# Two down tiles loaded into free gate slots and split before the fifth inner product, two token rows loaded between the last token tiles

## The chip, the cores and the metric

The program runs on the 8 cores of one Trainium2 chip. All cores run the same instructions, each for its own 128 of the 1024 tokens; they don't exchange data. The time is the device time of one execution in microseconds, which the slowest core sets. Each core has TensorE (PE, matrix products), VectorE (DVE), ScalarE (ACT), GpSimd (POOL) and SyncE (SP), which here only issues transfers. Each engine works through its own queue in order and waits there for semaphores of the others.

## The reference

One layer, x is 1024 x 1024 in float32:

```
h    = rmsnorm(x); proj = h @ w_in            # columns: conv a, conv gate, pool, q, k, v
mix  = concat(conformer_conv, multiscale_pool, stick_breaking_attention)
x    = x + mix @ w_out
h2   = rmsnorm(x)
val, gate = split(h2 @ ffn_up)                # 2816 columns each
gate = gelu(causal_dwconv(gate))              # width 3
x    = x + (val * gate) @ ffn_down
out  = rmsnorm(x)
```

## The kernel before

**Splitting.** The large products are made of three float32r products: each operand is split into a high part (ScalarE copies it into float32r) and a low part (raw minus high, on VectorE or GpSimd). A product then is high x high, high x low and low x high. A low part so always follows its high part, and TensorE needs both.

**Start.** Every core makes keys for all 1024 tokens. Their transposed input comes in 16 tiles `x_raw` (8 row blocks k, for two halves of the tokens), the key weights in 8 tiles `wk_raw`. Token tiles have 6 buffers. SP (`load_x`, line 351) loads them in the order 0, 8, 1 to 7, 9 to 15 and waits, from the seventh on, until the buffer's tile before is split (`x_low`). Behind the last of them SP issues `load_rows` (line 362): the same tokens as 8 row tiles `xn`, 512 KB each, whose squares ScalarE sums for the first norm. Then `vecs`, and in turn own-column weights `own_w` (512 KB) and value weights `w_raw` (256 KB). ScalarE squares rows 0 to 3 behind the high part of token tile 15, VectorE makes the scales from them (`row_scale`, line 1133), TensorE spreads them over a row (line 561, first pair "x2" in its timeline), after four rows of the third bank of the second half of the keys. The second half's products, of the first of four banks, are the first that need tiles 9 to 15.

VectorE's queue is then: keys of the first half, `row_scale(1)`, the low parts of value-weight tiles 8 to 12 (the fifth lies in `w_raw_c`), and only then `keys_out(1)` (line 1148), whose first step copies the second scale row `rstd_row` out of the bank. TensorE makes the own-column products (line 593): ten tiles of 16 instructions; before the fourth it waits for that copy (`row_read`).

**The FFN** at the end of the program. The 2816 hidden columns are 22 tiles of 128, in `NG = 6` groups of `GRP = 4` (the last, group 5, has tiles 20 and 21). A group needs its value weights (`val_raw`, 2 MB), gate weights (`gate_w`, one slot of 8 for a tile, tile f in slot f % 8) and down weights (`down_raw`, 4 buffers, tile f in f % 4). For each group TensorE makes the value product, two gate pairs (L761), the transposes of the value rows (L790), then `down(f)` for its tiles: six products each, three for each half of the output. Gate tiles 16 to 21 lie in slots 0 to 5, so slots 6 and 7 are free once the eighth gate pair is read.

ScalarE makes the high parts (`down_high`, L1038), the GELU (L1045), `val_out` (L1052), `inner_high` (L1059). VectorE makes the low parts of the first `DOWN_V = 3` down tiles of a group (`down_low`, L1295), GpSimd that of the fourth (L512), and VectorE the inner product gate x value (`inner_out`: L1302, then its low part L1305, which waits for ScalarE's high part). Down tiles 20 and 21 have their parts in the columns of `val_hi` and `val_lo` that group 5's narrower value product leaves free. In group 4 VectorE's order is: taps of the last gate pair, low part of 16, inner product, low parts of 17 and 18, then 20 and 21, then the inner product of group 5. SP loads 20 and 21 into the buffers of 16 and 17 when these are split (`wait_down_low`, line 291). Behind the last `down` of group 4 TensorE waits for `inner_low` of group 5, the parts of 20 and 21, and makes 12 products; then comes the final norm.

## Time and profile before

| | |
|---|---|
| median of the timed runs (2, 276.49 to 276.69) | 276.59 us |
| the profiled execution | 278.42 us |
| its span, first to last instruction, core 6 | 276.3 us |
| spans of cores 0 to 7 | 270.8, 273.1, 270.3, 273.2, 274.3, 270.6, 276.3, 270.5 us |
| busy on core 6: PE, DVE, ACT, POOL | 95%, 68%, 52%, 16% |
| share of the chain that ended last: PE, DVE, issue, ACT, DMA | 85%, 6%, 3%, 3%, 2% |
| L512, GpSimd's down low part | 5 times, mean 2840 ns |
| L523 down_hi x inner_hi, one product | 40 times, mean 408 ns |

A profile line names the engine, the line of the kernel, the operation, output <- input with shapes, the count, and the time. Starts are in us from the start of the core's span. "[1.64 <-DVE ...]" is how long the engine was idle before, and whose work ended that. In the chain, "issue" is time in which the engine waited for nothing that the profile shows. PEclk is TensorE's granted clock as a share of 2.4 GHz. The products are pipelined: their recorded times overlap.

### The profile page before, as it was taken

The numbers are of one execution on the slowest core, as the hardware profiler recorded it, in microseconds if no ns is written. First come the engines' busy times: TensorE is split into PE (matmuls) and PEld (weight loads), VectorE is DVE, ScalarE is ACT, GpSimd is POOL, SyncE is SP. The second block draws the span as 40 slices with busy tenths as digits, with TensorE's granted clock in tenths as the row PEclk, the third lists the DMA queues.
The fourth block names the chain that finished last, engine by engine and source line by source line (L and its number), as shares of the span: only waits on it lengthen the run. The fifth ranks groups of instructions, "written<-read, shape, count | busy, mean of one in ns | idle before, by whom it ended". The sixth has DMA issues, their size and how long they took to land.

```text
span 276.3 us, 4206 instructions; the slowest of 8 cores (270.3 to 276.3 us)
## 1 busy us (share of the span) xinstructions
PE 263.3 (95%) x1658; PEld 228.5 (83%) x1658; DVE 187.8 (68%) x313; ACT 142.3 (52%) x224; POOL 42.9 (16%) x49
## 2 busy tenths in 40 slices
PE   7899999959999999999999999999999999999971
PEld 7688888959987777878889999888888988999850
DVE  1765417746969999995200459498787997879763
ACT  3756466616006566748530653481764456536543
POOL 1104400717063000000000030012003040040220
PEclk9999999997999999999999999999999999999998
DMA  5997999998102423111299699999999999680302
GB/s 127 296 259 224 264 282 300 343 303 271 39 0 78 152 76 139 38 64 65 78 278 353 226 329 355 327 329 268 318 345 283 323 346 344 227 285 21 120 33 76
DMA packets 18915, 59.29 MB, mean 215 GB/s; under 512 B 2000, under 2 KB 4432, under 8 KB 18256
## 3 DMA queue, kind: packets, MB, share of 16 engines
q1 hardware_dynamic: 18608, 58.75, 66.2%
q8 instruction: 13, 0.21, 0.3%
q10 hardware_dynamic: 288, 0.27, 0.3%
q14 instruction: 6, 0.05, 0.1%
HBM read 58.49 MB, written 0.52 MB: 214 GB/s over the span
## 4 chain that ended last, share of the span: by engine, by line
PE 85%; DVE 6%; issue 3%; ACT 3%; DMA 2%; SPq 0%; ACTq 0%; DVEq 0%
PE psum L523 33%; PE psum L529 16%; PE psum L761 12%; PE psum L593 8%; PE psum L732 5%; PE psum L651 3%; PE psum L692 3%; PE psum L625 2%; DMA x_raw<-in_xT 2%; DVE val_lo L1249 2%; DVE down_lo L1295 2%; DVE val_lo L1295 1%; PE psum L790 1%; PE psum L637 1%; ACT down_hi L1038 1%
## 5 line engine op out<-in xcount | busy, mean ns | idle before, releaser
L1249 DVE TENSOR_TENSOR val_lo<-val_raw,val_hi 128x1024 fp32r<-128x1024 f32 (+1 forms) x24 | 26.0, 1132 | 25.7 <-ACT val_hi L1014 25.7
L761 PE MATMUL psum<-x1g,gate_w 128*128 128x130 f32 x352 | 41.3, 275 | 0.0
L761 PEld LDWEIGHTS psum<-x1g,gate_w 128*128 128x128 f32 x352 | 40.6, 191 | 0.5
L512 POOL TENSOR_TENSOR down_lo<-down_raw_b,down_hi 128x1024 fp32r<-128x1024 f32 x5 | 14.2, 2840 | 84.7 <-ACT down_hi L1038 84.7
L529 PE MATMUL psum<-x_hi,w_hi 128*128 128x512 f32 x64 | 24.6, 391 | 1.6 <-ACT x_hi L865 1.6
L523 PE MATMUL psum<-w_hi,x_hi 128*128 128x512 f32 x64 | 26.1, 408 | 0.0
L523 PE MATMUL psum<-w_hi,x_lo 128*128 128x512 f32 x64 | 25.0, 391 | 0.0
L523 PE MATMUL psum<-w_lo,x_hi 128*128 128x512 f32 x64 | 25.0, 390 | 0.0
L529 PE MATMUL psum<-x_lo,w_hi 128*128 128x512 f32 x64 | 24.9, 390 | 0.0
L529 PE MATMUL psum<-x_hi,w_lo 128*128 128x512 f32 x64 | 24.9, 389 | 0.0
L593 PE MATMUL psum<-xog,own_w 128*128 128x160 f32 (+2 forms) x160 | 22.0, 301 | 2.9 <-issue 2.9
L593 PEld LDWEIGHTS psum<-xog,own_w 128*128 128x128 f32 x160 | 21.7, 202 | 3.3 <-issue 3.1
L1014 ACT ACTIVATE val_hi<-val_raw 128x1024 fp32r<-128x1024 f32 (+1 forms) x24 | 21.6, 977 | 0.0
L1223 DVE TENSOR_TENSOR_SCAN keep<-keep 128x1024 f32<-128x1024 f32 (+1 forms) x9 | 20.3, 2254 | 0.0
L1181 DVE SCALAR_TENSOR_TENSOR acc<-conv_u,vecs,acc 128x130 f32<-128x130 f32 x58 | 19.4, 398 | 0.0
L1045 ACT ACTIVATE hidden<-hidden 128x256 f32<-128x256 f32 x11 | 4.6, 418 | 27.1 <-DVE hidden L1286 27.0
L523 PE MATMUL psum<-val_hi,x_hi 128*128 128x512 f32 (+1 forms) x48 | 18.5, 386 | 0.0
L1115 DVE SCALAR_TENSOR_TENSOR x_lo<-x_raw,gains,x_hi 128x512 fp32r<-128x512 f32 x16 | 12.5, 805 | 8.5 <-ACT x_hi L865 8.4
L523 PE MATMUL psum<-val_hi,x_lo 128*128 128x512 f32 (+1 forms) x48 | 18.0, 376 | 0.0
L523 PE MATMUL psum<-val_lo,x_hi 128*128 128x512 f32 (+1 forms) x48 | 18.0, 375 | 0.0
L523 PE MATMUL psum<-down_hi,inner_hi 128*128 128x512 f32 x40 | 16.3, 408 | 0.1
L865 ACT ACTIVATE x_hi<-x_raw,gains 128x512 fp32r<-128x512 f32 x16 | 11.3, 724 | 9.3 <-DMA x_raw<-in_xT 9.3
(173 smaller groups left out, 526.1 us busy)
## 6 DMA issues: line engine op xcount, KB each, us to landing
gate_w<-in_gate_w SPq DMA_DIRECT2D x22, 512.0 KB, 13.2
val_raw<-in_val_w SPq DMA_DIRECT2D x5, 2048.0 KB, 12.3
down_raw_a<-in_down_w SPq DMA_DIRECT2D x12, 512.0 KB, 5.3
own_w<-in_own_w SPq DMA_DIRECT2D x10, 512.0 KB, 17.0
down_raw_b<-in_down_w SPq DMA_DIRECT2D x10, 512.0 KB, 6.6
x_raw<-in_xT SPq DMA_DIRECT2D x16, 256.0 KB, 8.0
wout<-in_wout SPq DMA_DIRECT2D x6, 512.0 KB, 12.4
wk_raw<-in_wk SPq DMA_DIRECT2D x8, 256.0 KB, 8.0
```

Source lines behind the costliest of these rows:

```text
L512: tt(down_part(1, f), quarters(down_raw[f % 4]), down_part(0, f).bitcast(F32), ALU.subtract).then_inc(s["down_low_p"], 1)
L523: ins = mm(dst, lhs[a], rhs[b], start=(first and n == 0), stop=(last and n == 2), **check)
L529: return mm(bank[PAIRS * h + c].rearrange("p (t n) -> p t n", n=P), (w_hi, w_lo)[a][:, k, c * P:(c + 1) * P], (x_hi, x_lo)[b][:, HT * h:HT ...
L593: ins = mm(bank[own_bank(j)][:, 0:TAIL - t0], own_w[:, j % OWN_SLOTS, k, :], xog[:, k, t0:], start=(k == 0), stop=(k == KT - 1))
L732: ins = mm(bank[j // 2][:, (j % 2) * 256:(j % 2) * 256 + EXT], out_weights(n, j), mixT[:, k, :], start=(n == 0 and j % 2 == 0), stop=(n == ...
L761: ins = mm(bank[4 + m % 2][:, i * 256:i * 256 + EXT], gate_w[:, (f + i) % TT, k, :], x1g[:, k, :], start=(k == 0 and i == 0), stop=(k == K ...
L865: A(x_hi[:, HT * h:HT * (h + 1), k, :], x_raw[:, at % X_SLOTS, :].rearrange("p (t n) -> p t n", n=P), ACT.Copy, scale=gains[:, 0, k:k + 1] ...
L1014: A(val_hi[:, k, 0:n], val_raw[:, g % 2, k, 0:n], ACT.Copy).then_inc(s["val_high"], 1)
L1115: stt(x_lo[:, tiles, k, :], x_raw[:, X_POS[n] % X_SLOTS, :].rearrange("p (t n) -> p t n", n=P), gains[:, 0, k:k + 1], x_hi[:, tiles, k, :] ...
L1181: ins = stt(total, rows, w, total, ALU.mult, ALU.add)
L1223: own.done(nc.vector.tensor_tensor_scan(back, back, back, 1.0, ALU.mult, ALU.bypass))
L1249: tt(val_lo[:, k, 0:n], val_raw[:, g % 2, k, 0:n], val_hi[:, k, 0:n].bitcast(F32), ALU.subtract).then_inc(s["val_low"], 1)
```

## The change

Three things change, and the semaphore counts with them.

1. SP issues row tile 0 before token tile 14 and row tile 1 before token tile 15. Row tiles 2 to 7 follow as before.
2. SP issues down tiles 20 and 21 in the fourth group's turn (g = 3), behind gate tiles 20 and 21, into gate slots 6 and 7. Their wait for a split of 16 and 17 is gone. They count on the gate slots' semaphores.
3. ScalarE makes the high parts of 20 and 21 before `inner_high(4)` and before those of 18 and 19. The low part of 20 passes from VectorE to GpSimd, ahead of 19's; VectorE keeps 21's.

```diff
+LAST = GRP * (NG - 1)
+LAST_SLOT = 6
+DOWN_ORDER = list(range(LAST - 2)) + [LAST, LAST + 1, LAST - 2, LAST - 1]
...
+        def wait_down_high(eng, f):
+            eng.wait_ge(s["down_high"], DOWN_ORDER.index(f) + 1)
+        def down_rows(f):
+            if f < LAST:
+                return down_raw[f % 4]
+            return gate_w[:, LAST_SLOT + f - LAST].rearrange("p k n -> p (k n)")
...
             for n in range(KT + 1, 2 * KT):
+                if n >= 2 * KT - 2:
+                    load_rows(n - 2 * KT + 2)
                 load_x(n)
-            for t in range(TT):
+            for t in range(2, TT):
                 load_rows(t)
...
-            for g in range(NG):
+            for g in range(NG - 1):
                 for f in group_tiles(g):
                     load_down(f)
...
+                if g == NG - 3:
+                    for f in group_tiles(NG - 1):
+                        slot = LAST_SLOT + f - LAST
+                        load("gate", slot, down_rows(f), io["down_w"][f])
...
-            for g in range(NG):
-                for f in group_tiles(g)[DOWN_V:]:
-                    pool.wait_ge(s["down_high"], f + 1)
-                    tt(down_part(1, f), quarters(down_raw[f % 4]), down_part(0, f).bitcast(F32),
-                       ALU.subtract).then_inc(s["down_low_p"], 1)
+            for g in range(NG - 2):
+                down_low(GRP * g + DOWN_V)
+            down_low(LAST)
+            down_low(LAST - 1)
...
                     down_high(g, slice(0, 2))
                     gelu(2 * g + 2)
+                    down_high(g + 1)
                     inner_high(g)
                     down_high(g, slice(2, GRP))
                     val_out(g + 1)
-                    down_high(g + 1)
...
-            down_low(NG - 1)
+            down_low(NG - 1, slice(1, 2))
             inner_out(NG - 1)
```

SP's queue at the start, before: `consts`, the last seven token tiles, the row tiles (`xn_a` is 0 to 3, `xn_b` 4 to 7), and the weights behind them.

```order
L340 DMA consts<-in_consts 128x384
L340 DMA x_raw<-in_xT 128x512 x7
L340 DMA xn_a<-in_xn 128x1024 x4
L340 DMA xn_b<-in_xn 128x1024 x4
L340 DMA vecs<-in_vecs 128x421
L340 DMA own_w<-in_own_w 128x1024
L340 DMA w_raw<-in_wv 128x512
```

The same place in the changed kernel:

```order
L369 DMA consts<-in_consts 128x384
L369 DMA x_raw<-in_xT 128x512 x5
L369 DMA xn_a<-in_xn 128x1024
L369 DMA x_raw<-in_xT 128x512
L369 DMA xn_a<-in_xn 128x1024
L369 DMA x_raw<-in_xT 128x512
L369 DMA xn_a<-in_xn 128x1024 x2
L369 DMA xn_b<-in_xn 128x1024 x4
L369 DMA vecs<-in_vecs 128x421
```

Two row tiles now stand between the last three token tiles; the rest keeps its order.

ScalarE's queue in the tail, before, from the value rows' high parts of group 5 on (`hidden` is the GELU, `down_hi` the high parts of 16 and 17, then 18 and 19, `val_hi<-down_raw_a` those of 20 and 21):

```order
L1014 ACTIVATE val_hi<-val_raw 128x2x256 x4
L1045 ACTIVATE hidden<-hidden 128x256
L1038 ACTIVATE down_hi<-down_raw_a 128x1024 x2
L1045 ACTIVATE hidden<-hidden 128x256
L1059 ACTIVATE inner_hi<-inner 128x512
L1038 ACTIVATE down_hi<-down_raw_b 128x1024 x2
L1052 ACTIVATE val_rows<-psum,rstd_col 128x256
L1038 ACTIVATE val_hi<-down_raw_a 128x4x256 x2
L851 ACT_TABLE_LOAD
```

And in the changed kernel:

```order
L1053 ACTIVATE val_hi<-val_raw 128x2x256 x4
L1084 ACTIVATE hidden<-hidden 128x256
L1077 ACTIVATE down_hi<-down_raw_a 128x1024 x2
L1084 ACTIVATE hidden<-hidden 128x256
L1077 ACTIVATE val_hi<-gate_w 128x4x256 x2
L1098 ACTIVATE inner_hi<-inner 128x512
L1077 ACTIVATE down_hi<-down_raw_b 128x1024 x2
L1091 ACTIVATE val_rows<-psum,rstd_col 128x256
L890 ACT_TABLE_LOAD
```

The pair for 20 and 21 went from behind `val_out` to ahead of `inner_high`.

VectorE's queue in the tail, before (tile 16, the inner product and its low part, tiles 17 and 18, tiles 20 and 21, the last inner product):

```order
L1295 TENSOR_TENSOR down_lo<-down_raw_a,down_hi 128x1024
L1302 TENSOR_TENSOR inner<-psum,hidden 128x512
L1305 TENSOR_TENSOR inner_lo<-inner,inner_hi 128x512
L1295 TENSOR_TENSOR down_lo<-down_raw_a,down_hi 128x1024
L1295 TENSOR_TENSOR down_lo<-down_raw_b,down_hi 128x1024
L1295 TENSOR_TENSOR val_lo<-down_raw_a,val_hi 128x4x256 x2
L1302 TENSOR_TENSOR inner<-psum,hidden 128x256
```

And in the changed kernel:

```order
L1334 TENSOR_TENSOR down_lo<-down_raw_a,down_hi 128x1024
L1341 TENSOR_TENSOR inner<-psum,hidden 128x512
L1344 TENSOR_TENSOR inner_lo<-inner,inner_hi 128x512
L1334 TENSOR_TENSOR down_lo<-down_raw_a,down_hi 128x1024
L1334 TENSOR_TENSOR down_lo<-down_raw_b,down_hi 128x1024
L1334 TENSOR_TENSOR val_lo<-gate_w,val_hi 128x4x256
L1341 TENSOR_TENSOR inner<-psum,hidden 128x256
```

One of the two `val_lo` rows is gone. GpSimd's queue, which ended with five `down_lo` rows, now ends with four, one `val_lo<-gate_w,val_hi` (tile 20) and the fifth `down_lo` (tile 19).

## Rows read from the trace of the kernel before

**Rows 1.** Spans and granted clock of the cores (us, clock)

```profile
core 4: 274.3 us, clock 0.991
...
core 6: 276.3 us, clock 0.991
```

**Rows 2.** Chain that ended last, core 6: start us, us, what

```profile
7.96 35.70 PE psum L529 x156
...
59.31 2.89 issue
62.20 15.18 PE psum L593 x112
```

**Rows 3.** Chain that ended last, core 1

```profile
58.75 1.82 issue
60.57 13.50 PE psum L593 x112
```

**Rows 4.** Timeline, core 6, DVE: start us, us, operation, [idle before]

```profile
60.81 0.69 DVE L1108 TENSOR_TENSOR w_lo<-w_raw_c,w_hi 128x512 fp32r<-128x512 f32 x1 [2.76 <-ACT w_hi L859]
61.42 0.68 DVE L1151 COPY rstd_row<-psum 128x512 f32<-128x512 f32 x1
```

**Rows 5.** Timeline, core 6, ACT, 16 to 70 us

```profile
30.82 0.72 ACT L865 ACTIVATE x_hi<-x_raw,gains 128x512 fp32r<-128x512 f32 x1 [2.44 <-DMA x_raw<-in_xT]
...
60.14 0.63 ACT L859 ACTIVATE w_hi<-w_raw_c 128x512 fp32r<-128x512 f32 x1 [2.82 <-DMA w_raw_c<-in_wv]
```

**Rows 6.** Timeline, core 6, SP's DMA issues

```profile
12.82 13.35 SPq L340 DMA_DIRECT2D x_raw<-in_xT  x7
```

**Rows 7.** Core 6 by stretch: busy of engines, PEclk, DMA share, GB/s

```profile
24.00:26.00 2.00, 2.00 (x10) 1.68 (x9) 1.01 (x3) 1.69 (x3) 1.61 (x2) 1.00 0.75 249
26.00:28.00 2.00, 2.00 (x10) 1.65 (x10) 2.00 (x3) 2.00 (x4) 2.00 (x4) 1.00 0.27 66
60.00:65.00 5.00, 2.80 (x14) 2.83 (x15) 3.78 (x6) 2.77 (x5) 1.44 (x2) 0.81 1.02 323
```

**Rows 8.** Timeline, core 6, PE, last stretch

```profile
262.87 0.48 PE L523 MATMUL psum<-down_hi,inner_hi 128*128 128x512 f32 x1
...
265.52 0.39 PE L523 MATMUL psum<-down_hi,inner_lo 128*128 128x512 f32 x1
267.55 0.50 PE L523 MATMUL psum<-val_hi,inner_hi 128*128 128x512 f32 x1 [1.64 <-DVE inner_lo L1305]
```

**Rows 9.** Timeline, core 6, ACT, last stretch

```profile
255.32 0.42 ACT L1045 ACTIVATE hidden<-hidden 128x256 f32<-128x256 f32 x1
...
258.57 2.00 ACT L1038 ACTIVATE down_hi<-down_raw_b 128x1024 fp32r<-128x1024 f32 x2
```

**Rows 10.** Timeline, core 6, DVE, last stretch

```profile
258.69 0.69 DVE L1305 TENSOR_TENSOR inner_lo<-inner,inner_hi 128x512 fp32r<-128x512 f32 x1 [0.70 <-ACT inner_hi L1059]
259.30 1.22 DVE L1295 TENSOR_TENSOR down_lo<-down_raw_a,down_hi 128x1024 fp32r<-128x1024 f32 x1
260.44 1.22 DVE L1295 TENSOR_TENSOR down_lo<-down_raw_b,down_hi 128x1024 fp32r<-128x1024 f32 x1
261.90 4.31 DVE L1295 TENSOR_TENSOR val_lo<-down_raw_a,val_hi 128x1024 fp32r<-128x1024 f32 x2 [0.24 <-ACT val_hi L1038]
```

**Rows 11.** Timeline, core 6, POOL, its first and last split

```profile
185.53 2.45 POOL L512 TENSOR_TENSOR down_lo<-down_raw_b,down_hi 128x1024 fp32r<-128x1024 f32 x1 [20.51 <-ACT down_hi L1038]
...
260.64 3.27 POOL L512 TENSOR_TENSOR down_lo<-down_raw_b,down_hi 128x1024 fp32r<-128x1024 f32 x1 [14.88 <-ACT down_hi L1038]
```

**Rows 12.** Line 1295 alone, core 6, 250 to 270 us: ns min/median/max

```profile
L1295 DVE TENSOR_TENSOR val_lo<-down_raw_a,val_hi x2: 1226/2164/3101, 261.9 to 265.0; 128x1024 fp32r<-128x1024 f32 x2
```

**Rows 13.** Timeline, core 6, DVE, first group's third split

```profile
185.67 3.40 DVE L1295 TENSOR_TENSOR down_lo<-down_raw_b,down_hi 128x1024 fp32r<-128x1024 f32 x1
```

**Rows 14.** Timeline, core 4, PE, first product of the last group

```profile
264.40 0.50 PE L523 MATMUL psum<-val_hi,inner_hi 128*128 128x512 f32 x1 [1.82 <-DVE inner_lo L1305]
```

**Rows 15.** Core 4 by stretch, columns as in rows 7

```profile
266.00:268.00 2.00, 2.00 (x7) 1.51 (x5) 0.75 (x2) 0.69 (x2) 0.00 (x0) 0.50 0.00 0
```

More of the change, by code:

```diff
@@ L289, in wait_side_bank, with wait_down_rows @@
                 eng.wait_ge(s["z_read"], HEADS)
+        def wait_down_high(eng, f):
[4 more added lines that the diff above has]
+            return gate_w[:, LAST_SLOT + f - LAST].rearrange("p k n -> p (k n)")
+        def wait_down_rows(eng, f):
+            if f < LAST:
+                eng.wait_ge(dma["down"][f % 4], 16 * (f // 4 + 1))
+            else:
+                slot = LAST_SLOT + f - LAST
+                eng.wait_ge(dma["gate"][slot], 16 * ((FT - 1 - slot) // TT + 2))
         def wait_down_low(eng, f):
             g, n = divmod(f, GRP)
[L294 removed]
+            if f == LAST:
+                eng.wait_ge(s["down_low_p"], NG - 1)
+            elif f > LAST:
+                eng.wait_ge(s["down_low_v"], DOWN_V * (NG - 1) + f - LAST)
+            elif n < DOWN_V:
                 eng.wait_ge(s["down_low_v"], DOWN_V * g + n + 1)
+            elif g == NG - 2:
+                eng.wait_ge(s["down_low_p"], NG)
             else:
[L297 removed]
+                eng.wait_ge(s["down_low_p"], g + 1)
         def key_bank(b):
@@ L1030, in down_high @@
                 for f in group_tiles(g)[tiles]:
-                    act.wait_ge(dma["down"][f % 4], 16 * (f // 4 + 1))
+                    wait_down_rows(act, f)
                     if f < GRP:
```

15 lines of the change are left out of this document (9 added, 6 removed).

## The prediction

> **What bounds the kernel now.** I read the cores' spans first, then the chain that ended last, then each engine's timeline around the two places where TensorE stands still. The execution is as long as its slowest core: core 6, 276.3 us, with core 4 next at 274.3 [rows 1]. In its chain TensorE's products follow one another almost throughout. What is not a product is an idle stretch in the first third, a stretch where another engine carries the chain while TensorE works on, and an idle stretch before the last group.
>
> The first idle stretch is 2.89 us from 59.31, between the third and the fourth own-column tile. The 112 products behind it take 15.18 us [rows 2]. On core 1 the idle is 1.82 us and the same 112 products take 13.50 [rows 3]. The reader is to see two prices there: the idle time, and on core 6 another 15.18 - 13.50 = 1.68 us. What TensorE waits for is the copy of the scale row (`keys_out`), which VectorE starts at 61.42, right behind the low part of value-weight tile 12 at 60.81 [rows 4]. That low part waits for ScalarE's high part at 60.14, which waited 2.82 us for its transfer [rows 5]. So this idle time is a late transfer, seen through an in-order queue.
>
> Was the transfer queue full all the time before? SP issues the last seven token tiles between 12.82 and 26.17, each when a buffer comes free [rows 6]. The DMA engines' share is 0.75 from 24 to 26 us and 0.27 from 26 to 28. In the stretch with the idle time, 60 to 65 us, the granted clock is 0.81: for part of it the lower level, 1.2 GHz instead of 2.4, which is where the 1.68 us come from [rows 7].
>
> At the end TensorE's last product of tile 19 starts at 265.52 and the first of tile 20 at 267.55, with 1.64 us idle, put down to VectorE's low part of the inner product [rows 8]. From 262.87 to 265.52 there are eleven steps of a product, so 0.24 us each, and without a wait the next would start at 265.76. The wait costs 267.55 - 265.76 = 1.8 us, and the slower first product (0.50 against 0.39) about 0.1.
>
> **The change, part by part.** *Row loads between the token tiles.* Nothing is added: two loads of 512 KB leave SP before, instead of behind, tiles 14 and 15. They fill what the DMA engines leave idle from 24 to 28 us on core 6: 0.25 x 2 + 0.73 x 2 = 1.96 us [rows 7]. All that is queued behind comes that much earlier, if the queue stays full until tile 12's transfer, as its share near 1 suggests. The idle 2.89 becomes 0.93. The bounds: 0 (the transfers are slow for another reason) and 2.89 (all gone). I take 1.96, the measured idle time. What TensorE pays for the lower clock is not counted on the median, see below.
>
> What pays for it: tiles 14 and 15 stand behind 1 MB more. At 60 to 65 us the engines move 323 GB/s [rows 7], so at most 3.2 us. Tile 15's high part is made at 30.82 now [rows 5], 0.72 us long, and its low part takes VectorE another 1.0, an estimate. TensorE comes to it 33 products before the row-scale pair that ends the 156; at 35.70 / 156 = 0.229 us each [rows 2] that is 7.96 + 35.70 - 7.55 = 36.1. The slack is 3.6 us, so I cost it at nothing; without that cover it costs what exceeds it.
>
> *Tiles 20 and 21 through gate slots 6 and 7.* Two loads of 512 KB move from the tail, where they waited for a split, to the end of the fourth group's gate loads, far ahead of their use. They cost nothing there: the loads behind them in SP's queue wait for splits of the fourth group anyway, and the transfers are due only when tile 20 is split, behind the fifth group's first half.
>
> *The order of the splits.* ScalarE makes the high parts of 20 and 21 behind the GELU that starts at 255.32, so at about 255.64 and 256.60, each 1.0 us long as in the pair at 258.57 [rows 9]. It idles there now: its next work is the inner product's high part, which it finishes just ahead of VectorE's row at 258.69 [rows 10], some 0.4 us after the two copies would end. So they cost nothing. VectorE has one low part less to make. It falls to GpSimd, which now makes 20's, then 19's.
>
> Here the busy times alone mislead. VectorE's queue in the tail is: inner low at 258.69, tile 17 at 259.30, tile 18 at 260.44, tile 20 at 261.90 (the same rows). GpSimd starts tile 19 at 260.64 and takes 3.27 us [rows 11]. VectorE's low part of tile 20, started in the middle of that, takes 3.10 instead of 1.22 us [rows 12]: it ends 1.09 behind GpSimd's end at 263.91. In the first group GpSimd starts at 185.53 and takes 2.45 [rows 11]; VectorE's next split, at 185.67, takes 3.40 [rows 13]. So the two don't work on such rows at once. Who asks first has all of its instruction; the other stands. GpSimd takes about 2.25 us from when VectorE has let go.
>
> Now the new order, step by step on core 6. GpSimd starts tile 20 at 256.75 (ScalarE's end plus 0.07) and ends at about 259.15. VectorE's inner low, ready at 258.69, stands until then and ends near 259.7 instead of 259.38. TensorE comes to tile 16 twelve products before 262.87, at 260.0, so that is hidden. Tile 17 follows at 259.63 and ends at 260.85. But GpSimd asks for tile 19 at 260.64, as before, and tile 18 comes to VectorE's head only at about 260.77, not 260.44. GpSimd is first by 0.13 us. It runs to about 263.1, and tile 18's low part ends 1.09 later, at 264.2. TensorE wants tile 18 at 262.87 [rows 8]: a stall of 1.35 us and a slower first product. The last 12 + 12 products then run without a wait, as 21's low part and the inner product are ready by 266.6. The last group starts at 264.25 + 2.88 = 267.1 instead of 267.55. **Tail: 267.55 - 267.1, rounded to 0.4 us, with the saved slow first product 0.5.** The bounds are 0.4 and 1.9 (GpSimd not first).
>
> The Trainium skill, SBUF — State Buffer, section Who interferes with whom, has it that a VectorE instruction with two SBUF inputs and a GpSimd instruction that reads SBUF exclude each other for a whole instruction, and that issue order decides who blocks. The 3.10 us above agree. By that rule the tail gives 0.5 us; by busy times alone 1.9.
>
> **Sum.** Core 6, profiled: 276.3 - 1.96 - 1.68 (its clock, which core 1 kept with an idle of 1.82) - 0.5 = 272.2. The profiled execution took 278.42, that is 2.1 beyond its span, and stands 1.83 above the median of 276.59. Without core 6's 1.68 it would be 276.74, so I take the median to be without it and subtract it only once: 276.59 - 1.96 - 0.5 = **274.1 us**.
>
> **Rivals.** *A. VectorE gets tile 18 in first.* The margin is 0.13 us of two estimates. In the first group GpSimd's lead was 0.14 and it won, which speaks for my forecast; a GpSimd split that runs 0.2 shorter alone would turn it. Then the tail gives 1.9: 276.59 - 1.96 - 1.9 = 272.7.
>
> *B. The start gives nothing.* The transfers up to tile 12 may be bounded by something other than the idle 4 us, or another core is then the slowest. For it: the cores' idle times differ much (2.89 and 1.82) with the same program. 276.59 - 0.5 = 276.1.
>
> *C. Slower: the clock falls behind the moved stall.* On core 4 an idle of 1.82 us ahead of the last group [rows 14] was followed by a granted clock of 0.50 from 266 to 268 [rows 15], and six of its twelve products took 0.2 us longer. Now 24 products stand behind the stall. If the first six are again at full speed and 18 at 1.2 GHz, 3.6 us are added: 274.1 + 3.6 = 277.7. From 13 slow products on the kernel is slower than before. Against it: the stall of 1.35 us is shorter than either idle before the last group, 1.64 and 1.82.
>
> *D. Tile 15 is too late.* It needs more than 3.6 us; 1 MB is 3.2. If it happens a us or so is lost: about 275.
>
> **How the numbers follow.** Forecast 0.55, A 0.21, B 0.14, C 0.06, D 0.04. The likeliest gives 274.1; its own range, with 2.89 or 1 us taken from the start, is 273.2 to 275.1. From A with a full start (271.8) to B is 0.9 of the chance: 271.9 to 276.2. Two per cent, about what a measurement of this kernel can tell from no change, is 271.06 or less for faster, 282.1 or more for slower. Faster: only A with more than I count, 0.05. Slower: 0.01. Within: 0.94.
>
> **What would show it.** Right: token row tiles 0 and 1 squared without a wait behind tile 15; DMA share near 1 from 24 to 28; the high part of value tile 12 near 58.2 on core 6 and TensorE's idle there under 1 us, the clock full; GpSimd's splits of 20 and 19 near 256.75 and 260.64; VectorE's tile 18 some 3.4 us long; TensorE idle about 1.35 before tile 18 and not before tile 20. Wrong: tile 18's low part at 1.22 us (A), a share still low or tile 12 at 60 (B), a granted clock near 0.5 in the last 6 us (C), idle at 36 us (D).

## The result, and the profile after

| | before | after |
|---|---|---|
| first comparison, median | 276.87 us (10 runs; 276.66 without two at 307 and 309) | 273.78 us (11 runs) |
| ratio, with its 95% interval | | 0.990 [0.987, 0.993] |
| profiled execution, its span | 278.42, 276.3 us | 273.53, 271.3 us |
| GpSimd's down low part, mean of one | 2840 ns | 2680 ns |

The changed kernel takes 1.0% less: 2.7 us of the 276.59 shown ahead, and the median is 273.8 where 274.1 was predicted. By the bound of two per cent it is no change. In two later comparisons, on two chips, the ratio was 0.9929 [0.9896, 0.9962] and 0.9887 [0.9848, 0.9926]. Now and then cores of a die run at a lower clock for much of an execution; such executions are left out below, and of such a profile only the other cores are read.

The spans of the cores in the profiled execution after:

```profile
core 1: 271.1 us, clock 0.996
...
core 4: 271.3 us, clock 0.997
...
core 7: 271.0 us, clock 0.995
```

Before, cores 4 and 6 stood at 274.3 and 276.3 us with a mean clock of 0.991 [rows 1]. Now the eight lie between 269.1 and 271.3, and none is below 0.993. The slowest three are those whose first product with a token tile started latest, at 7.73 to 8.02 us; on the other five it was 6.02 to 7.52. The change doesn't touch that. Core 6 had 7.96 before and 6.02 now, so 1.94 us of its shorter span are not the change's.

**The start.** The stretches of core 6 that [rows 7] shows of before (us; busy of PE, PEld, DVE, ACT, POOL; PEclk, DMA share, GB/s):

```profile
24.00:26.00 2.00, 2.00 (x11) 1.65 (x10) 1.49 (x3) 1.62 (x3) 1.99 (x3) 1.00 0.97 282
26.00:28.00 2.00, 2.00 (x11) 1.65 (x10) 0.96 (x2) 0.33 (x2) 0.88 (x2) 1.00 1.01 383
60.00:65.00 5.00, 5.00 (x43) 5.00 (x43) 3.13 (x6) 2.45 (x6) 4.05 (x3) 1.00 0.96 271
```

ScalarE's timeline on core 6 (start, us, what, idle before):

```profile
29.74 0.72 ACT L904 ACTIVATE x_hi<-x_raw,gains 128x512 fp32r<-128x512 f32 x1 [1.25 <-DMA x_raw<-in_xT]
30.37 1.04 ACT L909 ACTIVATE xn_a<-xn_a 128x1024 f32<-128x1024 f32 x1
...
54.04 0.63 ACT L898 ACTIVATE w_hi<-w_raw_c 128x512 fp32r<-128x512 f32 x1 [1.76 <-DMA w_raw_c<-in_wv]
```

And the chain that ended last on core 6, where the own-column tiles were broken at 59.31 before, between the third and the fourth [rows 2]:

```profile
55.91 15.44 PE psum L632 x128
```

The DMA engines are busy from 24 to 28 us, 0.97 and 1.01 against 0.75 and 0.27. The first row tile is squared right behind token tile 15's high part. The high part of value-weight tile 12 is at 54.04 instead of 60.14, of which 1.94 us are core 6's earlier start. TensorE goes through the 128 products of eight own-column tiles without a pause, at the full clock. On all eight cores the share is 0.91 or more in both stretches, and the 128 products run without a pause.

Token tile 15 pays for it. On core 6 its high part is at 29.74 instead of 30.82, but that core also started 1.94 us earlier. On the other cores but core 3 it is 2.2 to 3.8 us later. Core 4, which started at nearly the same time in both (7.91 and 7.93), before and then after:

```profile
30.37 0.72 ACT L865 ACTIVATE x_hi<-x_raw,gains 128x512 fp32r<-128x512 f32 x1 [2.48 <-DMA x_raw<-in_xT]
```

```profile
32.88 0.72 ACT L904 ACTIVATE x_hi<-x_raw,gains 128x512 fp32r<-128x512 f32 x1 [2.15 <-DMA x_raw<-in_xT]
```

TensorE has no idle there on any core. Tile 12 differs by core too: in the median over the cores it came 2.6 us earlier, on cores 2 and 7 it came 1.4 and 0.2 us later.

**The tail.** TensorE on core 4 (L562 are the products of `down`, L829 two transposes between tiles 17 and 18):

```profile
258.00 0.39 PE L562 MATMUL psum<-down_hi,inner_lo 128*128 128x512 f32 x1
258.23 0.38 PE L829 MATMUL psum<-consts,val_rows 128*128 128x128 f32 x2
259.74 0.50 PE L562 MATMUL psum<-down_hi,inner_hi 128*128 128x512 f32 x1 [1.12 <-DVE down_lo L1334]
...
262.62 0.40 PE L562 MATMUL psum<-val_hi,inner_hi 128*128 128x512 f32 x1
...
265.19 0.40 PE L562 MATMUL psum<-val_hi,inner_lo 128*128 128x512 f32 x1
```

VectorE on core 4: the inner product's low part, the low parts of 17, 18 and 21.

```profile
254.19 1.02 DVE L1344 TENSOR_TENSOR inner_lo<-inner,inner_hi 128x512 fp32r<-128x512 f32 x1 [0.70 <-ACT inner_hi L1098]
255.14 1.21 DVE L1334 TENSOR_TENSOR down_lo<-down_raw_a,down_hi 128x1024 fp32r<-128x1024 f32 x1
256.27 3.41 DVE L1334 TENSOR_TENSOR down_lo<-down_raw_b,down_hi 128x1024 fp32r<-128x1024 f32 x1
259.61 1.21 DVE L1334 TENSOR_TENSOR val_lo<-gate_w,val_hi 128x1024 fp32r<-128x1024 f32 x1
```

GpSimd on core 4: the low parts of 20 and 19.

```profile
252.26 2.40 POOL L546 TENSOR_TENSOR val_lo<-gate_w,val_hi 128x1024 fp32r<-128x1024 f32 x1 [11.00 <-ACT val_hi L1077]
256.13 2.47 POOL L546 TENSOR_TENSOR down_lo<-down_raw_b,down_hi 128x1024 fp32r<-128x1024 f32 x1 [1.46 <-ACT down_hi L1077]
```

GpSimd asks for tile 19 at 256.13, VectorE for tile 18 at 256.27, 0.14 us later. VectorE's instruction takes 3.41 us and ends 1.08 behind GpSimd's. TensorE waits for it ahead of tile 18, idle for 1.12 us. The last group (262.62) follows tile 19 without a gap, where core 6 waited 1.64 us before [rows 8]. All eight cores show this: idle 1.11 to 1.12 ahead of tile 18, a lead of 0.12 to 0.14 us.

### The profile page after: what moved, and what is told of

The parts are those of the page before. It is cut to its first block, busy times and chain, and to the rows that moved or that the text cites. A ratio compares the mean times of both kernels' runs of the same rounds, so it can differ in the third digit from the quotient of the medians.

```text
span 271.3 us, 4206 instructions; the slowest of 8 cores (269.1 to 271.3 us)
## 1 busy us (share of the span) xinstructions
PE 262.3 (97%) x1658; PEld 227.7 (84%) x1658; DVE 186.2 (69%) x312; ACT 141.3 (52%) x224; POOL 44.1 (16%) x50
## 4 chain that ended last, share of the span: by engine, by line
PE 84%; DVE 6%; DMA 5%; ACT 2%; issue 2%; SPq 0%; ACTq 0%; DVEq 0%
PE psum L562 35%; PE psum L568 16%; PE psum L800 12%; PE psum L632 7%; DMA xo<-in_xT 3%; DVE down_lo L1334 3%; PE psum L690 3%; PE psum L731 3%; PE psum L664 2%; DMA x_raw<-in_xT 2%; PE psum L771 2%; DVE val_lo L1288 2%; PE psum L829 1%; DVE inner_lo L1344 1%; PE psum L676 1%
## 5 line engine op out<-in xcount | busy, mean ns | idle before, releaser
L562 PE MATMUL psum<-w_hi,x_hi 128*128 128x512 f32 x64 | 26.1, 408 | 0.0
L562 PE MATMUL psum<-w_hi,x_lo 128*128 128x512 f32 x64 | 25.1, 392 | 0.0
L546 POOL TENSOR_TENSOR down_lo<-down_raw_b,down_hi 128x1024 fp32r<-128x1024 f32 x5 | 13.4, 2680 | 71.3 <-ACT down_hi L1077 71.3
L562 PE MATMUL psum<-w_lo,x_hi 128*128 128x512 f32 x64 | 25.0, 390 | 0.0
L632 PEld LDWEIGHTS psum<-xog,own_w 128*128 128x128 f32 x160 | 20.0, 190 | 0.2
L632 PE MATMUL psum<-xog,own_w 128*128 128x160 f32 (+2 forms) x160 | 20.1, 287 | 0.0
L562 PE MATMUL psum<-val_hi,x_hi 128*128 128x512 f32 (+1 forms) x48 | 18.5, 386 | 0.0
L562 PE MATMUL psum<-val_hi,x_lo 128*128 128x512 f32 (+1 forms) x48 | 18.0, 376 | 0.0
L562 PE MATMUL psum<-val_lo,x_hi 128*128 128x512 f32 (+1 forms) x48 | 18.0, 376 | 0.0
L562 PE MATMUL psum<-down_hi,inner_hi 128*128 128x512 f32 x40 | 16.3, 408 | 1.2 <-DVE down_lo L1334 1.1
```

What stands on the lines that cost most here:

```text
L546: tt(down_part(1, f), quarters(down_rows(f)), down_part(0, f).bitcast(F32), ALU.subtract).then_inc(s["down_low_p"], 1)
L562: ins = mm(dst, lhs[a], rhs[b], start=(first and n == 0), stop=(last and n == 2), **check)
L632: ins = mm(bank[own_bank(j)][:, 0:TAIL - t0], own_w[:, j % OWN_SLOTS, k, :], xog[:, k, t0:], start=(k == 0), stop=(k == KT - 1))
```

## The experiments

They ran on three chips, which I call chip A, B and C (the rivals A to D of the prediction are something else), and e13 on a fourth. All kernels of one chip are compared with the kernel before on that chip. The changed kernel ran on B and C, its two parts singly on A alone, so that parts and whole are not set side by side on one chip. "Low clock" counts the executions of one core whose mean granted clock was 0.990 or less, of all core executions: such a core ran for some microseconds at 1.2 GHz. It is a rough count: cores 4 and 6 of the profile ahead fell for a stretch and stand at 0.991 [rows 1], and it doesn't tell a fall at the start from one in the tail. "Middle core" is the median span over the eight cores, then over the runs. The ratio is given with its interval.

| kernel (runs) | chip | median us | low clock | middle core | ratio to before |
|---|---|---|---|---|---|
| before (29) | A | 275.06 | 27 of 232 | 271.0 | |
| e1 row loads only (12) | A | 274.87 | 10 of 96 | 270.75 | 0.9975 [0.995, 1.0001] |
| e2 tail only (10) | A | 273.72 | 1 of 80 | 270.48 | 0.9973 [0.9941, 1.0006] |
| e3 tile 19 on VectorE (9) | A | 272.16 | 2 of 72 | 268.7 | 0.991 [0.9878, 0.9941] |
| e4 GpSimd waits for 18 (9) | A | 273.29 | 3 of 72 | 270.25 | 0.9958 [0.9927, 0.999] |
| before (20) | B | 275.29 | 22 of 160 | 271.05 | |
| e8 the changed kernel (8) | B | 273.32 | 0 of 64 | 270.15 | 0.9929 [0.9896, 0.9962] |
| e5 keys first (10) | B | 274.50 | 5 of 80 | 270.77 | 0.9981 [0.9962, 0.9999] |
| e9 e1, tail idle filled (9) | B | 273.66 | 1 of 72 | 270.7 | 0.9957 [0.9928, 0.9986] |
| e6 one row load (5) | B | 273.52 | 0 of 40 | 270.1 | 0.994 [0.9921, 0.9958] |
| before (8) | C | 277.01 | 14 of 64 | 272.23 | |
| e11 the changed kernel (6) | C | 274.02 | 0 of 48 | 270.38 | 0.9887 [0.9848, 0.9926] |
| e10 tile 19 on VectorE (6) | C | 272.10 | 0 of 48 | 269.12 | 0.9832 [0.9794, 0.9871] |
| e12 e10 with keys first, rows back (5) | C | 272.73 | 0 of 40 | 268.9 | 0.9866 [0.9813, 0.9919] |

**e1, the row loads alone.** The kernel before with part 1 of the change.

```diff
             for n in range(KT + 1, 2 * KT):
+                if n >= 2 * KT - 2:
+                    load_rows(n - 2 * KT + 2)
                 load_x(n)
-            for t in range(TT):
+            for t in range(2, TT):
                 load_rows(t)
```

> The kernel before with the two row tiles moved ahead of token tiles 14 and 15, and the tail untouched. My theory (the moved loads fill idle transfer time; what is behind them comes about 2 us earlier): TensorE idle before the fourth own-column tile under 0.5 us on every core (2.9 at most before), the high part of value tile 12 no later than 57 us, DMA share near 1 from 24 to 28 us; the tail waits 1.6 to 1.8 us before the last group as before. Time 2.0 to 2.6 us under the kernel before, 274.0 to 274.9. Rival (the start gives nothing, all of the gain is in the tail): idle times at the start as before, time within 0.5 us of the kernel before.

The absolute time was as expected (274.87), the distance to before was not: 0.25% of 275, 0.7 us, and by medians 0.2. The mechanism is there: no core is idle at the own columns. Why is it worth so little on this chip? One reason is that there was less to gain: in e2 below, with the row loads where they were, four cores are idle there, for 0.2 to 0.9 us. The other is in the tail. TensorE on core 1 of this kernel:

```profile
262.43 0.50 PE L525 MATMUL psum<-val_hi,inner_hi 128*128 128x512 f32 x1 [2.02 <-DVE inner_lo L1307]
...
266.55 0.49 PE L525 MATMUL psum<-val_hi,inner_lo 128*128 128x512 f32 x1
```

The same on core 0:

```profile
256.79 0.38 PE L792 MATMUL psum<-consts,val_rows 128*128 128x128 f32 x2
...
261.52 0.50 PE L525 MATMUL psum<-val_hi,inner_hi 128*128 128x512 f32 x1 [1.56 <-DVE inner_lo L1307]
...
264.17 0.40 PE L525 MATMUL psum<-val_hi,inner_lo 128*128 128x512 f32 x1
```

and core 1's stretch, whose PEclk is the last but two:

```profile
264.00:266.00 2.00, 2.00 (x6) 1.62 (x5) 0.63 (x2) 0.69 (x2) 0.00 (x0) 0.50 0.00 0
```

From the first product of the last group to its last it is 266.55 - 262.43 = 4.12 us on core 1 and 2.65 on core 0: 1.47 us more, with a granted clock of 0.50 and products that follow one another every 0.43 instead of 0.23 us. The profile has three such cores, 1, 3 and 4, with 2.0, 2.2 and 1.9 us idle before, and 1.5, 1.0 and 0.9 us lost behind it; the other five were idle for 1.6 and kept the clock. The expectation had 1.6 to 1.8 for all. The three differ from the five by a late transfer. On core 1 ScalarE waits for down tile 21, and VectorE's low part of it waits for ScalarE:

```profile
258.76 1.06 ACT L1040 ACTIVATE val_hi<-down_raw_a 128x1024 fp32r<-128x1024 f32 x1 [2.40 <-DMA down_raw_a<-in_down_w]
```

```profile
259.86 1.23 DVE L1297 TENSOR_TENSOR val_lo<-down_raw_a,val_hi 128x1024 fp32r<-128x1024 f32 x1 [0.36 <-ACT val_hi L1040]
```

VectorE is idle there for 0.52 and 0.21 us on cores 3 and 4, and hardly on the other five. So about 1.6 us of the tail's idle stand there with the collision of the low parts alone, and what is beyond them goes with tile 21's transfer, which SP can issue only when tile 17 is split.

The slowest core sets the time, and one slow core of eight is enough: in the timed runs 7 of 12 had one (median 275.05), 5 had none (273.39). For the kernel before on this chip it is 18 of 29 (275.33), and 11 (274.25). Among the runs without such a core the row loads gained 274.25 - 273.39 = 0.86 us. In the others they don't show, since another core is the slowest for another reason.

**e2, the tail alone.** The changed kernel with the row loads put back (the reverse of e1's diff).

> The kernel before with the tail part of the change alone (tiles 20 and 21 through the gate slots, split ahead of the inner product, GpSimd takes 20), the start as before. My theory (the stall only moves): TensorE idle 1.1 us before tile 18 and none before tile 20, VectorE's split of 18 takes 3.4 us, the last group starts 0.4 to 0.6 us earlier than without the part; time 0.3 to 0.7 us under the kernel before. The start's idle times are up to 2.9 us. Rival (the tail part gives its full 1.9 us and the start gives the rest): time 1.5 to 2 us under.

0.7 us by the ratio, 275.06 - 273.72 = 1.3 by medians, which is more than the 0.3 to 0.7 expected. The middle core gained 0.5, what was predicted for the tail, and the low clocks went from 27 of 232 to 1 of 80. ScalarE doesn't wait for tile 21's transfer on any core, as it did in e1. Seven cores show the stall of 1.12 to 1.14 us ahead of tile 18. Core 0 did on its own what rival A had described. Its VectorE:

```profile
256.30 1.21 DVE L1332 TENSOR_TENSOR down_lo<-down_raw_b,down_hi 128x1024 fp32r<-128x1024 f32 x1
257.43 3.41 DVE L1332 TENSOR_TENSOR val_lo<-gate_w,val_hi 128x1024 fp32r<-128x1024 f32 x1
```

its GpSimd:

```profile
256.43 3.33 POOL L544 TENSOR_TENSOR down_lo<-down_raw_b,down_hi 128x1024 fp32r<-128x1024 f32 x1 [1.74 <-ACT down_hi L1075]
```

and its TensorE:

```profile
258.52 0.38 PE L827 MATMUL psum<-consts,val_rows 128*128 128x128 f32 x2
...
262.19 0.50 PE L560 MATMUL psum<-val_hi,inner_hi 128*128 128x512 f32 x1 [0.49 <-DVE inner_lo L1342]
```

VectorE came with tile 18 by 0.13 us first, so 18 took 1.21 us and GpSimd's 19 took 3.33. But then VectorE's next, tile 21, stood behind GpSimd and took 3.41 us. From the transposes to the last group it is 262.19 - 258.52 = 3.67 us here, 4.39 in the changed kernel's core 4 and 4.73 in e1's core 0. So rival A is worth 1.06 us over the old tail, not the 1.9 I gave it: the collision moves on to the next low part.

**e3, tile 19 on VectorE.** The changed kernel; GpSimd makes only tile 20's low part in the tail.

```diff
-                eng.wait_ge(s["down_low_v"], DOWN_V * (NG - 1) + f - LAST)
-            elif n < DOWN_V:
-                eng.wait_ge(s["down_low_v"], DOWN_V * g + n + 1)
-            elif g == NG - 2:
-                eng.wait_ge(s["down_low_p"], NG)
+                eng.wait_ge(s["down_low_v"], DOWN_V * (NG - 1) + 1 + f - LAST)
+            elif n < DOWN_V or g == NG - 2:
+                eng.wait_ge(s["down_low_v"], DOWN_V * g + n + 1)
...
             down_low(LAST)
-            down_low(LAST - 1)
...
-                    down_low(g, slice(1, DOWN_V))
+                    down_low(g, slice(1, GRP))
...
             pe.wait_ge(s["inner_low"], NG)
+            wait_down_low(pe, LAST)
             wait_down_low(pe, FT - 1)
```

> The changed kernel with the low part of tile 19 made by VectorE too, behind 18 and ahead of 21; GpSimd then has only tile 20 in the tail. My theory (GpSimd's request for 19 at a moment when VectorE still holds 17 blocks 18): VectorE's splits of 17, 18, 19, 21 at 1.22 us each, one behind the other, no idle of TensorE before tile 18 and none or under 0.2 us before tile 20; 1.3 to 1.4 us under the changed kernel, about 272.4. Rival (tile 18 is late for another reason, its high part or its transfer): 18 stays late and the time is the changed kernel's or longer, as VectorE has more to do.

272.16, as the theory had it. VectorE on core 4:

```profile
255.86 2.35 DVE L1332 TENSOR_TENSOR down_lo<-down_raw_b,down_hi 128x1024 fp32r<-128x1024 f32 x2
258.13 1.21 DVE L1332 TENSOR_TENSOR val_lo<-gate_w,val_hi 128x1024 fp32r<-128x1024 f32 x1
```

and TensorE:

```profile
257.61 0.39 PE L559 MATMUL psum<-down_hi,inner_lo 128*128 128x512 f32 x1
...
257.97 0.48 PE L559 MATMUL psum<-down_hi,inner_hi 128*128 128x512 f32 x1
...
260.85 0.39 PE L559 MATMUL psum<-val_hi,inner_hi 128*128 128x512 f32 x1
```

Tiles 18 and 19 take VectorE 2.35 us together, less than tile 18 alone in the changed kernel, and nothing waits. From the last product of tile 17 to the first of 18 it is 0.36 us here and 259.74 - 258.00 = 1.74 in the changed kernel: the collision cost 1.38 us.

**e4, GpSimd waits for tile 18.** The changed kernel with one wait more on GpSimd.

```diff
             down_low(LAST)
+            pool.wait_ge(s["down_low_v"], DOWN_V * (NG - 1))
             down_low(LAST - 1)
```

> The changed kernel with one wait added: GpSimd begins tile 19 only when VectorE has finished 18. The work of each engine is the same. My theory: VectorE's split of 18 takes 1.22 us again and TensorE does not stand before tile 18; GpSimd runs 19 for about 2.4 us from then; VectorE's split of 21 now takes the blocked form, about 3.4 us, so that TensorE stands 0.7 to 1.1 us before the last group instead. Time 0 to 0.5 us under the changed kernel, 273.3 to 273.8. Rival (what counts is only how much both engines have to do, not who asks first): the split of 18 and the stall stay as in the changed kernel.

273.29: at the edge of the range, and with a middle core of 270.25 where the changed kernel has 270.15 and 270.38 on the other chips. It is not told apart from that kernel. The stall is gone from tile 18 and comes back six products later, ahead of tile 19, not ahead of the last group. TensorE on core 4:

```profile
259.70 0.51 PE L563 MATMUL psum<-down_hi,inner_hi 128*128 128x512 f32 x1 [0.91 <-POOL down_lo L546]
```

VectorE, with the low parts of 18, of 21, and of the last inner product:

```profile
255.05 1.21 DVE L1335 TENSOR_TENSOR down_lo<-down_raw_b,down_hi 128x1024 fp32r<-128x1024 f32 x1
256.19 1.21 DVE L1335 TENSOR_TENSOR val_lo<-gate_w,val_hi 128x1024 fp32r<-128x1024 f32 x1
...
258.38 1.55 DVE L1345 TENSOR_TENSOR inner_lo<-inner,inner_hi 128x256 fp32r<-128x256 f32 x1 [0.53 <-ACT inner_hi L1099]
```

and GpSimd, with 19:

```profile
256.34 3.30 POOL L546 TENSOR_TENSOR down_lo<-down_raw_b,down_hi 128x1024 fp32r<-128x1024 f32 x1 [2.90 <-DVE down_lo L1335]
```

Now GpSimd stands behind VectorE's 21, and behind GpSimd stands the small low part of the inner product: 1.55 us for what takes 0.42 alone on the changed kernel. In each of the three orders seen with tile 19 on GpSimd, one of VectorE's low parts pays: tile 18's in the changed kernel, tile 21's in e2's core 0, the inner product's here.

**e5, the keys first.** The kernel before, with no transfer moved: VectorE copies the scale row and makes the last keys ahead of the low part of value-weight tile 12.

```diff
-            for k in range(KT, KT + W_SLOTS):
+            for k in range(KT, KT + W_SLOTS - 1):
                 w_low(k)
             keys_out(1, ROW_BANK)
+            w_low(KT + W_SLOTS - 1)
```

> The kernel before with one line moved: on VectorE the copy of the scale row and the last keys (keys_out) stand ahead of the low part of value-weight tile 12 instead of behind it. No transfer moves. Theory (the start idle is a late transfer seen through VectorE's in-order queue): TensorE's idle of 0.9 to 2.9 us ahead of the fourth own-column tile is gone on every core though tile 12's transfer comes as late as before, and what TensorE pays shows later or not at all, when the values come to use tile 12; time as with the row loads moved, 274.4 to 275.0, the tail idle and its clock falls unchanged (about 6 runs in 10 with a core at 0.990 or less). Rival (something else ends that idle, the scale row itself or the keys are late): the idle stays, 275.1. Rival (the idle only moves to the values, since tile 12 is late there too): no idle at the own columns but one of 1 to 3 us where the values reach tile 12, 275.1.

274.50, and no core idle at the own columns or at the values: the theory. The low clocks stay, 5 of 80. In the profile tile 12 was late by less than in the one shown ahead (its high part starts between 54.56 and 57.66, against 54.89 and 60.14), so this alone would be weak; e12 below shows it with a tile that is late for certain.

**e6, one row load.** The changed kernel with row tile 0 ahead of token tile 14 and nothing ahead of 15.

```diff
-                if n >= 2 * KT - 2:
-                    load_rows(n - 2 * KT + 2)
+                if n == 2 * KT - 2:
+                    load_rows(0)
                 load_x(n)
-            for t in range(2, TT):
+            for t in range(1, TT):
```

> The changed kernel with one row load (tile 0) ahead of token tile 14 and none ahead of tile 15; the second stands behind the token tiles as before. Theory (what the row loads give is the idle of the DMA engines from 24 to 28 us, of which one load of 512 KB fills about 1.6 us): the share from 24 to 28 us falls a little under 1, tile 12 is up to 0.4 us later than in the changed kernel, TensorE's idle at the own columns stays at zero or is 0.1 to 0.5 us on a core or two; time the same within 0.2 us, 273.3 to 273.6. Rival (the second row load matters): the idle comes back at 0.5 to 1.5 us on several cores, 273.9 to 274.5. Rival (tile 15 was late by the second load): a first gain of up to 0.3 us.

273.52 against 273.32 of e8 on the same chip, with no idle at the own columns on any core. Core 0's stretches:

```profile
24.00:26.00 2.00, 2.00 (x11) 1.65 (x10) 1.25 (x3) 1.21 (x2) 1.15 (x2) 1.00 0.88 290
26.00:28.00 2.00, 2.00 (x11) 1.65 (x10) 1.92 (x3) 0.85 (x2) 1.00 (x2) 1.00 0.85 267
```

A little is left open there (mean over the cores 0.91 and 0.99), and the high part of tile 12 is not later: 53.9 us in the median over the cores, 54.4 in e8. The second row load ahead of a token tile gives nothing that these runs can tell, and tile 15's high part is about 1.6 us earlier without it (28.9 against 30.5 in the median over the cores, an estimate where ScalarE's rows of several tiles stand together).

**e8, the changed kernel on chip B.**

> The changed kernel itself, on the chip of the other experiments. Of the runs of the kernel before on this chip, 18 of 29 have at least one core with a mean granted clock of 0.990 or less; they have a median of 275.3 us, the other 11 one of 274.25. Theory: the change gives two things. It takes 0.5 us from every core's tail and the start idle from the cores that had one, so that the median of runs without such a core goes from 274.25 to about 273.4; and it makes the stall of 1.6 to 2.0 us ahead of the last group into one of 1.1 us, behind which the clock does not fall, so that hardly any run has such a core (under 1 in 8). Both together: median 273.2 to 273.7, 1.4 to 1.9 us under before. Rival, the parts as measured one by one add up without a shared term (0.25 of 0.9975 and 0.7 of 0.9973): 0.5 per cent, 273.7 to 273.9. Rival, the first comparison's ratio of 0.9901 holds on any chip: 272.4.

273.32, with no low clock in 64 core executions, and none in the 96 of the first comparison. By a bound of 0.991 there is one in each, in the slowest execution of each. The one here is the profiled core 4 (272.9 us), and it fell at the start, behind a wait of 1.82 us for the first token tile:

```profile
8.00:16.00 8.00, 7.93 (x28) 6.38 (x29) 6.29 (x10) 5.96 (x11) 1.21 (x1) 0.79 1.00 313
```

No profiled core of the changed kernel falls in the tail. The expectation was worked out for chip A, and the runs are on B. Of before's 20 runs here 13 had one, with a median of 275.64; the other 7 have 274.46. So of the 1.97 us between the medians 275.29 and 273.32, 0.83 are the low clocks (275.29 - 274.46) and 1.14 are the two parts of the change in runs without them. (By 0.991 it is 0.87 and 1.10.) The rival, that the parts of chip A simply add up to 0.5%, isn't told apart from the 0.7% here by the interval.

**e9, the tail idle filled.** The kernel of e1; before the last wait TensorE makes three products that nobody reads.

```diff
+            for _ in range(3):
+                mm(bank[5][:, 0:P], ones[:], ones[:], start=True, stop=True)
             pe.wait_ge(s["inner_low"], NG)
             wait_down_low(pe, FT - 1)
```

> The kernel before with the row loads moved (as e1_start_only), and three fp32 products of ones with ones into a free bank between the last product of tile 19 and the wait for the last inner product: 14 of these take 6.09 us at the program's start, so three take 1.3 us of the 1.6 to 2.0 us idle and the last group starts when it did. Theory (the granted clock falls in the last group because TensorE stood still for 1.6 to 2.2 us ahead of it; in e1_start_only 10 of 96 core executions had a mean clock of 0.990 or less, 7 of 12 runs had such a core, and those ran 275.05 against 273.39): hardly any such core, and the median falls from 274.87 to 273.4 to 273.8. Rival (the falls have nothing to do with that idle, they come from elsewhere or from the chip): again 5 to 8 runs of 12 with such a core, median 274.5 to 275.1. Rival (fillers delay the last group because they do not end in time): slower than e1_start_only by up to 0.5 us on the cores with the shortest idle.

273.66. TensorE on core 1:

```profile
259.07 0.83 PE L839 MATMUL psum<-ones 128*128 128x128 f32 x6
260.81 0.50 PE L525 MATMUL psum<-val_hi,inner_hi 128*128 128x512 f32 x1 [0.92 <-DVE inner_lo L1309]
```

Three fillers took 0.83 us, not the 1.3 I had expected, and left 0.9 to 1.5 us idle. That was enough: no core of the profile falls in the last group. Of 72 core executions one has a low clock, and that one is the profiled core 5, which fell at the start (its stretch from 8 to 16 us, behind a wait of 2.24 us for the first token tile):

```profile
8.00:16.00 8.00, 7.21 (x25) 5.81 (x26) 6.83 (x10) 6.93 (x11) 1.21 (x1) 0.79 1.01 308
```

The last group starts as late as in e1: from the transposes to its first product it is 4.76 us on core 1, 4.73 on e1's core 0. The middle core's span is the same (270.7 and 270.75), so what e9 has over e1 lies in the clock. The two ran on different chips, but on its own chip e9 stands with 1 of 72 against 22 of 160 for the kernel before. So most of the falls come from TensorE's standing still ahead of the last group. Those at the start, as on this core 5, are another matter, and the change leaves them.

**e10, e11, e12, on chip C.** e10 is e3 and e11 the changed kernel again. e12 is e3 with the row loads back behind the token tiles and e5's edit.

> The kernel of e3_dve19 once more, beside the changed kernel on one chip: only so can the two be compared, their medians of 272.16 and 273.32 are from two chips. Theory (with tile 19's low part on VectorE nothing collides in the tail: no stall ahead of 18, 20, and the last group follows without a gap): the changed kernel's delay of 1.28 us ahead of tile 18 is gone, so 1.2 to 1.7 us under the changed kernel on this chip, about 272.1. Rival (the two chips' difference made it): less than 0.6 us under it.

> The changed kernel on the same chip as e10_dve19_again and e12_keys_dve19_no_rows. Theory: 273.3 to 273.8 as on the two chips before, no core with a mean granted clock of 0.990 or less, 1.4 to 2.2 us under the kernel before. Rival (the chips differ by more): outside of that.

> The kernel of e3_dve19 with the row loads put back behind the token tiles and keys_out(1) moved ahead of the low part of value-weight tile 12 on VectorE: the tail without a collision, and the start without a transfer moved. Theory (tile 12's lateness costs only by what stands behind it in VectorE's queue): no idle at the own columns, time as e10_dve19_again within 0.3 us. Rival (the earlier transfers also help elsewhere, at the values or by the first half's keys): 0.4 to 1 us slower than it, with a wait of TensorE that e10_dve19_again does not have.

e10 stands 274.02 - 272.10 = 1.9 us under the changed kernel, 1.26 in the middle core: the theory, a little more than it said in time. It is the fastest kernel of the study on both chips where it ran.

e11 gained 3.0 us over before, more than expected, and it shows what the other profiles of the changed kernel don't: the start idle was not all gone, with 1.26 us left on core 4 and 0.42 on core 7. Core 4's ScalarE:

```profile
56.98 0.63 ACT L898 ACTIVATE w_hi<-w_raw_c 128x512 fp32r<-128x512 f32 x1 [1.29 <-DMA w_raw_c<-in_wv]
```

its VectorE and its TensorE:

```profile
58.25 0.69 DVE L1190 COPY rstd_row<-psum 128x512 f32<-128x512 f32 x1
```

```profile
59.04 13.50 PE L632 MATMUL psum<-xog,own_w 128*128 128x160 f32 x112 [1.26 <-issue]
```

Now core 4 of e12, ScalarE and then VectorE:

```profile
58.95 0.63 ACT L894 ACTIVATE w_hi<-w_raw_c 128x512 fp32r<-128x512 f32 x1 [2.53 <-DMA w_raw_c<-in_wv]
```

```profile
57.06 0.68 DVE L1186 COPY rstd_row<-psum 128x512 f32<-128x512 f32 x1
...
60.19 0.68 DVE L1143 TENSOR_TENSOR w_lo<-w_raw_c,w_hi 128x512 fp32r<-128x512 f32 x1
```

Tile 12 is 1.97 us later than in e11, and TensorE has no idle there, on this core or another. The tile itself isn't due; what was due was the copy behind it. e12's middle core is as fast as e10's (268.9 and 269.12); its median of five runs, 272.73, is 0.6 us higher, with the same waits and longer ones for the first token tile. Whether the row loads help elsewhere stays open by that much.

**e13, the kernel before on a fourth chip.**

> The kernel before itself, profiled a second time, to see how much of the start idle and of the clock's fall in the last group is the kernel's and how much the chip's. Theory (both vary from core to core and from chip to chip): TensorE idle ahead of the fourth own-column tile of 0.2 to 3 us on three to six of the eight cores and none on the rest, the tail idle of 1.6 to 2.2 us on all eight, and a granted clock near 0.5 within the last group on one to three of them, those with the longer tail idle. Rival (the start idle belongs to every core of this kernel): idle on all eight. Rival (the clock's fall in the last group goes by chip, not by the idle): none, or on cores with the shortest tail idle as well.

Of this profile cores 0 to 5 are read. The longest start idle among them is core 2's (its length in us, how often, its longest):

```profile
PE psum L593 <- issue: 0.3, 1, 0.3
```

Only cores 1 and 2 have any, 0.2 and 0.3 us, where the profile ahead has five with 0.5 to 2.9, four of them 1.2 or more (cores 6 and 1 in [rows 2, 3]). I had expected three to six. Tail idles were 1.6 to 1.8 us, and no core fell in the last group. So the longest start idle differs between these two executions, on two chips, by 2.6 us, nearly the change's whole gain, and a tail idle of 1.8 us may or may not cost the clock: core 0 in the profile ahead and core 4 here kept it behind 1.83, core 4 ahead did not behind 1.82 [rows 14, 15].

## Why the prediction was right, and where its sum was not

The time, the class and the direction were right; two terms were wrong in opposite directions. That they nearly cancel is luck: the sum came within 0.3 us of 273.8 with a start that is too large for the median and without a term for the clock.

*The start's mechanism* held: the DMA engines filled, tile 15 later but not too late, tile 12 early, the idle seen through VectorE's queue. Of its size for core 6 ("The idle 2.89 becomes 0.93", tile 12 "near 58.2") the profile says little, as that core started 1.94 us earlier and tile 12 was at 54.04. Kernels of one chip, with and without the two row loads moved, are the better measure of how much earlier tile 12's high part starts (median over the cores): e2 and e1 56.40 and 54.43, e5 and e8 56.01 and 54.42, e12 and e11 57.35 and 56.21. That is 2.0, 1.6 and 1.1 us, where 1.96 was forecast. Tile 15 came 2.0 to 2.1 us later in all three pairs, of the 3.2 allowed for. What failed is not the 1.96 but its use: I took the slowest core of one execution and subtracted what it would save from the median of the runs. On chip A the row loads gained 0.86 us in runs without a low clock and 0.2 in the median of all, because other cores and another cause set the time. On chip C the change gained 3.0 us in all; how much of that was a longer start idle I can't say, as before was not profiled there. The same holds for the first comparison: its parts were not run singly, so the sizes given here are those of chips A and B.

*The clock.* "What TensorE pays for the lower clock is not counted on the median" was the step of the sum that failed. It holds for core 6's fall at 60 to 65 us. But the fall on core 4 in the last group [rows 14, 15] was in my hands too, and I used it only for rival C, as a danger to the changed kernel. In 13 of 20 runs of before on chip B some core had a low clock, and the median carries 0.83 us for it. The changed kernel has none in 208 core executions, or two by the bound of 0.991: its stall is 1.12 us, in another place. That is a gain of about 0.8 us, an estimate from runs with and without a low clock, which the sum lacks, and it makes up for the start's excess.

*The gate slots* cost nothing, as said: no new wait. That they also gave something was not forecast: in e1 tile 21's late transfer adds 0.2 to 0.5 us to the idle of just the three cores whose clock falls, and early loads take it away. How much of the clock's gain is theirs and how much the shorter stall's, no run parts.

*The tail* was right nearly to the number. Said: GpSimd's split 2.40 long (it was 2.40), GpSimd first by 0.13 us (0.12 to 0.14), tile 18's low part 3.4 (3.41), a stall of 1.35 (the idle row says 1.12; start to start the delay is 1.38, against e3), no stall ahead of tile 20, gain 0.5. Measured: 4.73 - 4.39 = 0.34 from the transposes to the last group, and 0.08 within that group, 0.42; 0.5 in the middle core of e2. By busy times alone it would have been 1.9. The Trainium skill, SBUF — State Buffer, section Who interferes with whom, says that two SBUF inputs on VectorE and a reading GpSimd instruction shut each other out for a whole instruction in the order of issue; the rows of e2's core 0 and of the changed kernel agree with it, with the lead 0.13 us one way and 0.14 the other.

*The rivals.* A happened on one core of e2 and was mispriced: 1.06 us, as tile 21's low part then stands behind GpSimd. B (the start gives nothing) was near the truth in chip A's median: the second of its two conditions, "another core is then the slowest", is what happened there, the first, transfers bounded by something else, is not. C and D didn't happen: the granted clock stayed at 1.00 behind the 1.12 us stall while products ran, and TensorE never waited at 36 us.

## What to carry to other kernels

When the time is that of the slowest of eight cores, don't subtract one core's saving from the median: ask on how many cores and in which runs each loss occurs, and what is the slowest core's next loss. An idle stretch of TensorE close to the end has two prices, its length and the clock of what follows, and shortening it can win the second even where the first hardly moves. And of two engines that shut each other out, giving the second one a share didn't help where TensorE was waiting for one low part after the other: 1.21 us more of work on VectorE, for which TensorE never waited, took the place of 1.38 us of collision.

## What the runs showed of the hardware

- Two late low parts started 0.13 to 0.14 us apart cost VectorE 3.41 us for a 1.21 us instruction when GpSimd was first, and GpSimd 3.33 us for one of 2.4 when VectorE was. Small instructions pay as well: 1.55 us for 0.42.
- The granted clock fell to 0.50 within 2 us of the start of the last group on the three cores of e1 that had stood idle for 1.9 to 2.2 us, and cost 0.9 to 1.5 us over twelve products. With 0.9 to 1.5 us idle no core of e9 fell there, nor any profiled core of the changed kernel behind its 1.12. At 1.8 us both happened: one core of three fell.
- Transfers that the same program issues arrive differently by core and by execution: the high part of tile 12 started between 54.89 and 60.14 us in one execution of before, and the longest start idle was 2.9 us in one profile and 0.3 in one of another chip.
- Where two transfers of 512 KB were issued ahead of the last two token tiles, tile 15's high part started 2.0 to 2.1 us later, in the median over the cores, on each of three chips.
